# A float32 SwiGLU projection by seven block products, with eleven modulation chunks moved to the down projection

### What is the reference?

```python
# first_block: one layer, T = 512 tokens, D_MODEL = 1024, D_FF = 2816, all float32
mod = c_act @ w_ada[l] + b_ada[l]                  # six vectors of 1024
...                                                # attention, added to x
h2 = rmsnorm(x, g_ffn[l]) * (1.0 + sc2) + sh2
gate, up = jnp.split(h2 @ w_gu[l], 2, axis=-1)
x = x + ga2 * ((jax.nn.silu(gate) * up) @ w_down[l])
# then rmsnorm by g_final, and second_block:
mod = c_act @ mod_w[l] + mod_b[l]                  # shift, scale, gate
h = rmsnorm_2(x, norm_g[l]) * (1.0 + scale[:, None, :]) + shift[:, None, :]
u = h @ w_in[l]
...                                                # convolution, LRU, output projection
```

### What does the change do?

The first two pairs of chunks are multiplied as before. From the third on, a gate chunk and the up chunk of the same columns are taken as one product with 2x2 blocks: A11 and A12 are the low and high k halves of the gate chunk, the same halves of the up chunk are A21 and A22, and the normed activations are cut into 2x2 blocks of k half by token half. Seven products of half the k steps (four) by half the tokens (256) replace eight, for each of two tiles of 128 rows, so a round is 14 products of 12 matmuls of 256 columns where it was 96 matmuls of 512. The four sums of activations are made once. The weight sums S1 = A21+A22, S2 = S1-A11, S3 = A11-A21, S4 = A12-S2 are made anew in each of the nine rounds, S3 on GpSimd, the others on VectorE from a copy of A21 that ScalarE puts in PSUM; each then gets its high part on ScalarE and its low part on VectorE or GpSimd. The products' sums are gathered in PSUM, with copies by ScalarE and additions by VectorE. The stage of the up chunk is loaded again when GpSimd has made the low part of A22. The silu products are stored unsplit and split in four-tile pieces near the end. The eleven modulation chunks of the loop are now computed in the down projection, with the five that were there.

```diff
...
-C_DOWN = C_GU + 2 * (D_FF // NCOL)
+PLAIN = 2
+ROUNDS = D_FF // NCOL - PLAIN
+C_DOWN = C_GU + 2 * PLAIN
...
-ADA_LATE = [ADA_DOWN] + list(range(ADA_OUT, ADA_LOOP))
+ADA_LATE = list(range(ADA_OUT, ADA1 + ADA2))
+LATE_BUFS, LATE_ACCS = 5, 6
+LATE_LOADS = {2: range(0, 5), 3: (5,), 4: (6, 7), 5: (8, 9), 6: (10,), 7: (11, 12), 8: (13, 14), 9: (15,)}
+LATE_BETWEEN = {0: 5, 2: 6, 4: 5}
...
-LATE_AFTER = {(0, 1, 1): (0, 1), (0, 2, 0): (2, 3), (0, 2, 1): (4,)}
+LATE_AFTER = {(0, 2, 0): (0, 1), (0, 2, 1): (2, 3), (1, 0, 0): (4,), (1, 0, 1): (5,), (1, 1, 0): (6,), (1, 1, 1): (7,),
+              (1, 2, 0): (8,), (1, 2, 1): (9,), (2, 0, 0): (10,), (2, 0, 1): (11,), (2, 1, 0): (12,), (2, 1, 1): (13,),
+              (2, 2, 0): (14,), (2, 2, 1): (15,)}
...
+            def gate_stage_free(r):
+
+                sp.wait_ge(s_sadd, r * PER_SUM + SUM0)
+                sp.wait_ge(s_diff, r + (DIFF0 + 1))
+
+            def up_stage_free(r):
+
+                sp.wait_ge(s_blo, r * PER_PART + PART0)
+
+            for r in range(ROUNDS - 1):
+                gate_stage_free(r)
+                sp.dma_start(w_stage[b_gate][:], w_cols(a["w_gu"], 0, KD, r * NCOL + (PLAIN + 1) * NCOL)).then_inc(s_stage[b_gate], 16)
+                up_stage_free(r)
+                sp.dma_start(w_stage[b_up][:], w_cols(a["w_gu"], 0, KD, r * NCOL + (D_FF + (PLAIN + 1) * NCOL))).then_inc(s_stage[b_up], 16)
...
+            def block_lo(dst, src):
+
+                nc.gpsimd.tensor_tensor(dst[:, high_k, :], src, dst[:, low_k, :].bitcast(F32), ALU.subtract).then_inc(s_blo, 1)
+
+            def weight_parts(r, parts):
+
+                for part in parts:
+                    if part == 2:
+                        pool.wait_ge(s_stage[b_up], r * 16 + UP_STAGE0)
+                        nc.gpsimd.tensor_tensor(w_diff[:], w_stage[b_gate][:, low_k, :], w_stage[b_up][:, low_k, :], ALU.subtract).then_inc(s_diff, 1)
+                        continue
+                    q = {0: 1, 1: 2, 3: 3, 4: 4}[part]
+                    pool.wait_ge(s_bhi, r * PER_PART + q)
+                    src = {0: w_stage[b_gate][:, high_k, :], 1: w_stage[b_gate][:, low_k, :], 3: w_diff[:],
+                           4: w_stage[b_up][:, high_k, :]}[part]
+                    block_lo((w_a12, w_a11, None, w_s3, w_a22)[part], src)
+
+            weight_parts(0, (0, 1))
+            for q, (dst, src) in enumerate(((t_1, h_sum[:, low_k, low_t]), (t_2, h_sum[:, high_k, high_t]))):
+                pool.wait_ge(s_shi, T_HI[q])
...
+            with pool.Fori(1, ROUNDS) as r:
+                weight_parts(r, range(5))
+            lo_loop(C_DOWN, C_IN2 + 4)
             for n in range(C_IN2 + 4, first_y):
                 lo(n, n % 2)
...
+            def product(dst, w, m, rhs, opens, count=1):
+
+                ms = slice(m * P, (m + 1) * P)
+                for k in range(HK):
+                    wh, wl, rh, rl = w[:, k, ms], w[:, HK + k, ms], rhs[0][:, k, :], rhs[1][:, k, :]
+                    pe.matmul(dst, wh, rh, start=(opens and k == 0), stop=False, skip_group_check=True)
+                    pe.matmul(dst, wh, rl, start=False, stop=False, skip_group_check=True)
+                    mm = pe.matmul(dst, wl, rh, start=False, stop=(k == HK - 1), skip_group_check=True)
+                mm.then_inc(s_prod, count)
+
+            def first_products(r):
+
+                pe.wait_ge(s_blo, r * PER_PART + (PART0 - 3) if not isinstance(r, int) or r else 1)
+                if not isinstance(r, int):
+                    pe.wait_ge(s_u2, r * PER_COPY + (COPY0 + 3 - PER_COPY))
+                product(bank_c, w_a12, 0, b_21, True)
+                pe.wait_ge(s_blo, r * PER_PART + (PART0 - 2) if not isinstance(r, int) or r else 2)
+                if not isinstance(r, int):
+                    pe.wait_ge(s_cv, r * PER_CV + (CV0 + 3 - PER_CV))
+                product(bank_a[0], w_a11, 0, b_11, True)
+
+            def round_products(r, last=False):
+
+                pe.wait_ge(s_blo, r * PER_PART + 4)
+                pe.wait_ge(s_slo, r * PER_SUM + 1)
+                product(bank_b[0], w_s1, 0, b_t1, True)
+                pe.wait_ge(s_slo, r * PER_SUM + 3)
+                pe.wait_ge(s_cv, r * PER_CV + 1)
+                product(bank_a[0], w_s2, 0, b_t2, False)
+                pe.wait_ge(s_u2, r * PER_COPY + COPY0)
+                product(bank_c, w_a12, 1, b_21, True)
+                product(bank_a[1], w_a11, 1, b_11, True)
+                pe.wait_ge(s_blo, r * PER_PART + (PART0 - 1))
+                pe.wait_ge(s_u2, r * PER_COPY + (COPY0 + 2))
+                product(bank_a[0], w_s3, 0, b_t3, False)
+                pe.wait_ge(s_slo, r * PER_SUM + 2)
+                pe.wait_ge(s_cv, r * PER_CV + CV0)
+                product(bank_b[1], w_s1, 1, b_t1, True)
+                pe.wait_ge(s_slo, r * PER_SUM + 4)
+                pe.wait_ge(s_cv, r * PER_CV + (CV0 + 1))
+                product(bank_a[1], w_s2, 1, b_t2, False)
+                pe.wait_ge(s_blo, r * PER_PART + PART0)
+                pe.wait_ge(s_cv, r * PER_CV + (CV0 + 2))
+                product(bank_a[0], w_a22, 0, b_t4, False)
+                pe.wait_ge(s_slo, r * PER_SUM + 5)
+                product(bank_b[0], w_s4, 0, b_22, False)
+                pe.wait_ge(s_u2, r * PER_COPY + (COPY0 + 5))
+                product(bank_a[1], w_s3, 1, b_t3, False)
+                if not last:
+                    first_products(r + 1)
+                pe.wait_ge(s_cv, r * PER_CV + (CV0 + 6))
+                product(bank_a[1], w_a22, 1, b_t4, False)
+                pe.wait_ge(s_slo, r * PER_SUM + 6)
+                product(bank_b[1], w_s4, 1, b_22, False)
+
+            pe.wait_ge(s_up, 2 * PLAIN + 1)
+            first_products(0)
+            with pe.Fori(0, ROUNDS - 1) as r:
+                round_products(r)
+            round_products(ROUNDS - 1, last=True)
...
+            def copy_up_low(r, m):
+
+                if m == 0:
+                    act.wait_ge(s_stage[b_up], r * 16 + UP_STAGE0)
+                if not isinstance(r, int):
+                    act.wait_ge(s_slo, r * PER_SUM + (m - 1))
+                nc.scalar.activation(bank_v[m][:].rearrange("p (k c) -> p k c", k=HK), w_stage[b_up][:, low_k, m * P:(m + 1) * P],
+                                     ACT.Copy).then_inc(s_sv, 1)
+
+            def block_hi(dst, src):
+
+                nc.scalar.activation(dst[:, low_k, :], src, ACT.Copy).then_inc(s_bhi, 1)
...
+            def gate_hi(r, half):
+
+                if half == 0:
+                    act.wait_ge(s_stage[b_gate], r * 16 + GATE_STAGE0)
+                block_hi((w_a12, w_a11)[half], w_stage[b_gate][:, (high_k, low_k)[half], :])
...
+            def copy_block(dst, b, done):
+
+                act.wait_ge(s_prod, done)
+                nc.scalar.activation(dst, bank[b][:, 0:HT], ACT.Copy).then_inc(s_u2, 1)
+
+            def low_silu(m, made, count=1):
+
+                act.wait_ge(s_cv, made)
+                nc.scalar.activation(gate_half[m], gate_half[m], ACT.Silu).then_inc(s_sg, count)
+
+            def high_silu(m, made):
+
+                act.wait_ge(s_cv, made)
+                b = bank[BLOCK_BANK[m][1]][:, 0:HT]
...
+            def act_round(r, last=False):
+
+                at = r * PER_PROD
+                made = r * PER_CV
+                added = r * PER_SUM
+                copy_block(up_half[0], BLOCK_BANK[0][1], at + (PROD0 + 1))
+                copy_block(u2_half[0], BLOCK_BANK[0][0], at + (PROD0 + 2))
+                if not last:
+                    copy_up_low(r + 1, 0)
+                    copy_up_low(r + 1, 1)
+                copy_block(p2_half[1], SHARED_BANK, at + (PROD0 + 3))
+                if not last:
+                    gate_hi(r + 1, 0)
+                    act.wait_ge(s_prod, at + (PROD0 + 4))
+                    gate_hi(r + 1, 1)
+                low_silu(1, made + (CV0 + 1))
+                copy_block(up_half[1], BLOCK_BANK[1][1], at + (PROD0 + 6))
+                copy_block(u2_half[1], BLOCK_BANK[1][0], at + (PROD0 + 7))
+                if not last:
+                    weight_sum_hi(0, 0, added + (SUM0 + 1))
+                    weight_sum_hi(0, 1, added + (SUM0 + 2))
...
+                    low_silu(0, made + (CV0 + 8))
+                    act.wait_ge(s_prod, at + (PROD0 + 13))
+                    block_hi(w_a22, w_stage[b_up][:, high_k, :])
+                    act.wait_ge(s_prod, at + (PROD0 + 14))
+                    weight_sum_hi(2, 0, added + (SUM0 + 5))
+                else:
+                    hi_part(C_DOWN, C_DOWN % 2, stage_uses(C_DOWN))
+                    for q in (2, 3):
+                        nc.scalar.activation(ff_hi[:, 4 * q:4 * q + 4, :], ff[:, 4 * q:4 * q + 4, :], ACT.Copy).then_inc(s_ffhi, 1)
+                    hi_part(C_DOWN + 1, (C_DOWN + 1) % 2, stage_uses(C_DOWN + 1))
+                    nc.scalar.activation(ff_hi[:, 16:20, :], ff[:, 16:20, :], ACT.Copy).then_inc(s_ffhi, 1)
...
```

(163 more changed lines are left out.)

330 lines of the change are left out of this document (206 added, 124 removed).

### What does the profiler show before the change?

The page is one execution under the profiler, slowest core; times in us unless marked ns, Lnnn a source line. Parts: engine busy times, 40 slices in busy tenths (PEclk is TensorE's granted clock), DMA queues, the critical chain, the costliest instruction groups (busy, mean ns, idle before and its releaser), DMA issues.

```text
span 1046.3 us, 13984 instructions
## 1 busy us (share of the span) xinstructions
PE 1029.7 (98%) x5166; PEld 831.4 (79%) x5166; DVE 669.7 (64%) x1268; ACT 431.6 (41%) x601; POOL 471.6 (45%) x176
## 2 busy tenths in 40 slices
PE   7999999999999999999999999999999999999997
PEld 5687786767888888888888888888887778888886
DVE  6367997786776223323248223599999999886322
ACT  4244325884353212112233322444536888362232
POOL 0034342692424543534533544356774766733440
PEclk9999999999999999999999999999999999999999
DMA  9994231140326344454365233225231223323212
GB/s 327 349 285 136 81 111 51 43 163 1 121 81 201 120 137 144 130 175 136 120 203 180 83 108 111 81 81 155 86 96 65 81 81 97 105 81 113 89 41 80
DMA packets 127250, 128.90 MB, mean 123 GB/s; under 512 B 3552, under 2 KB 125280, under 8 KB 127200
## 3 DMA queue, kind: packets, MB, share of 16 engines
q1 hardware_dynamic: 125952, 127.38, 37.6%
q10 hardware_dynamic: 1248, 0.86, 0.3%
HBM read 126.13 MB, written 2.10 MB: 123 GB/s over the span
## 4 chain that ended last, share of the span: by engine, by line
PE 90%; DVE 3%; DMA 2%; ACT 1%; SPq 1%; POOL 1%; issue 1%; DVEq 0%; ACTq 0%
PE bank L734 22%; PE bank L736 22%; PE bank L735 22%; PE bank L1079 2%; PE bank L1050 2%; PE bank L922 2%; PE bank L1306 1%; PE bank L1308 1%; PE bank L1307 1%; PE bank L746 1%; PE bank L748 1%; PE bank L747 1%; DMA ada_stage<-in_w_ada 1%; PE bank L1264 1%; POOL w_lo L608 1%; PE bank L940 1%
## 5 line engine op out<-in xcount | busy, mean ns | idle before, releaser
L608 POOL TENSOR_TENSOR w_lo<-w_stage,w_hi 128x2048 fp32r<-128x2048 f32 x77 | 368.3, 4783 | 478.6 <-ACT w_hi L1377 478.6
L734 PE MATMUL bank<-act_hi,w_hi 128*128 128x512 f32 x832 | 329.2, 396 | 0.0
L736 PE MATMUL bank<-act_hi,w_lo 128*128 128x512 f32 x832 | 323.9, 389 | 0.0
L735 PE MATMUL bank<-act_lo,w_hi 128*128 128x512 f32 x832 | 323.8, 389 | 0.0
L1377 ACT ACTIVATE w_hi<-w_stage 128x2048 fp32r<-128x2048 f32 x78 | 149.3, 1914 | 234.5 <-PE bank L736 210.4
L734 PEld LDWEIGHTS bank<-act_hi,w_hi 128*128 128x128 f32 x832 | 156.3, 188 | 37.8 <-issue 4.9
L735 PEld LDWEIGHTS bank<-act_lo,w_hi 128*128 128x128 f32 x832 | 156.3, 188 | 32.9 <-issue 1.4
L736 PEld LDWEIGHTS bank<-act_hi,w_lo 128*128 128x128 f32 x832 | 156.2, 188 | 32.8
L2309 DVE SCALAR_TENSOR_TENSOR bank<-v_pad,vcol,bank 128x512 f32<-128x512 f32 x208 | 138.2, 746 | 0.0
L736 PE MATMUL bank<-ff_hi,w_lo 128*128 128x512 f32 x176 | 69.3, 394 | 0.0
L734 PE MATMUL bank<-ff_hi,w_hi 128*128 128x512 f32 x176 | 69.0, 392 | 0.0
(11 more groups left out here) (352 smaller groups left out, 1659.7 us busy)
## 6 DMA issues: line engine op xcount, KB each, us to landing
w_stage<-in_w_in SPq DMA_DIRECT2D x29, 1024.0 KB, 5.2
w_stage<-in_w_gu SPq DMA_DIRECT2D x22, 1024.0 KB, 5.2
ada_stage<-in_w_ada SPq DMA_DIRECT2D x20, 1024.0 KB, 11.6
w_stage<-in_w_out SPq DMA_DIRECT2D x12, 1024.0 KB, 5.1
ada_stage<-in_mod_w SPq DMA_DIRECT2D x12, 1024.0 KB, 5.4
w_stage<-in_w_down SPq DMA_DIRECT2D x8, 1024.0 KB, 5.1
late_stage<-in_w_ada SPq DMA_DIRECT2D x4, 1024.0 KB, 9.5
w_stage<-in_pw_w SPq DMA_DIRECT2D x4, 1024.0 KB, 5.1
```

Of the source, the lines that this page charges most:

```text
L608: nc.gpsimd.tensor_tensor(w_lo[b][:], w_stage[b][:], w_hi[b][:].bitcast(F32), ALU.subtract).then_inc(s_lo, 1)
L734: pe.matmul(dst, wh, rhs_hi(k), start=(first and k == 0), stop=False)
L735: pe.matmul(dst, wh, rhs_lo(k), start=False, stop=False)
L736: mm = pe.matmul(dst, wl, rhs_hi(k), start=False, stop=(last and k == n_k - 1))
```

### What were the times without the change?

| what | before |
|---|---|
| time, median of 3 runs | 1048.07 us |
| profiled execution's span | 1046.3 us |
| TensorE busy | 1029.7 us (98%), 5166 matmuls |
| VectorE, ScalarE, GpSimd busy | 669.7, 431.6, 471.6 us |
| one modulation step of 128x256 on VectorE | 490 ns |
| 334 to 531 us (loop of the gate and up projection): TensorE, VectorE, ScalarE, GpSimd busy | 197.00, 63.71, 44.30, 84.25 us |
| 541 to 666 us (down projection): TensorE, VectorE | 124.83, 53.60 us |
| granted TensorE clock in both stretches | 1.00 |

### What did the forecast say?

TensorE was taken to bound the kernel. Nine rounds at about 205 us for 200 before, plus 5 us of modulation matmuls and some 3 us for their late start, added some 12 us: 1059 us, range 1040 to 1069.

### Did it help?

New time over old: 1.0344, so slower.

The kernel after takes 1085.43 us (median of 4 runs, 1080.31 to 1086.33) beside 1048.07 us for the kernel before: a ratio of 1.0344, 95% interval 1.0321 to 1.0368, slower by 37 us. The profiled executions' spans are 1084.3 and 1046.3 us, 38.0 us apart.

A forecast was written before the change was run, and what follows sets the result against it.

The forecast's parts named there:

- A round's matmuls: Gate and up projection: 168 matmuls 0.12 us apart need 20.2 us, 2.0 less than a pair; 18 us over nine rounds.
- The chain behind the load: From a round's thirteenth product to the next round's seventh: 12.5 us against 10.1 us of TensorE work, a 2.4 us wait.
- The round with its wait: Gate and up projection: TensorE waits 2.4 us a round, so a round takes about 22.6 us.
- The start of the rounds: Ahead of the block rounds: some 7 us of waiting while the first sums are made.
- The moved modulation: Down projection: eleven chunks' matmuls add 5 us, and some 3 us because the chunks start only after the late splits.
- The sum: Nine rounds: seven intervals of 22.7, two of 20.2, less two products, plus 7 us: about 205 us for 200 before.
- The rival: Up chunk's stage reloaded soon enough, rounds at 20.2 us, modulation and start-up costs left: 1036 us; chance of faster 0.21.

The follow-up runs named there:

- the split load: Kernel after, with the up chunk's load split and the half that ScalarE copies issued early with the gate chunk's load: 1049.22 us, 1.0008 of before.

### Why the forecast had the direction and the wait right, and the time wrong

The main cause of the slower time is a wait in each of eight rounds and the half clock that follows seven of these waits. A round is the 14 products of one gate and one up chunk. The stage of the up chunk comes free only when GpSimd has made the low part of its last block, A22; the 1 MB load then takes 5.1 us, and the output copy that TensorE needs stands in ScalarE's list behind two copies that need this load. TensorE waited 19.9 us in the eight rounds. With the output copy put first and nothing else changed, the kernel took 1060.3 us in place of 1085.4; with the copied half of the chunk loaded early, 1049.2 us, and no such wait was left in the rounds. The forecast of 1059 us (range 1040 to 1069) missed by 26 us.

- **A round's matmuls.** Forecast: 20.2 us in place of 22.2. Measured: 19.49 us once nothing waits, as the matmuls start 0.116 us apart and not 0.12. Over nine rounds this pays 25 us, not 18. Of the 2.7 us a round, 0.46 are the two modulation matmuls that only move to the down projection; the block products themselves save 2.3.
- **The chain behind the load.** Forecast: 12.5 us from the thirteenth product to the seventh of the next round, with 10.1 us of work for TensorE in between, so a wait of 2.4 us a round. Measured: 2.3 to 2.5 us in seven rounds and 3.3 us in the first. This step held.
- **The round with its wait.** This step failed. It said that a round is the matmuls at full pace plus the wait, 22.6 us. It was 23.76 us, though the matmuls were cheaper than forecast. After seven of the eight waits the granted clock was 0.51 for some 3.4 us, that is the lower level of 1.2 GHz, and about 17 matmuls started 0.21 us apart in place of 0.116. In the gate and up projection 144 matmuls ran so, which cost 14 us; about 120 of them, some 11 us, were behind these seven waits. With twenty unread matmuls put into each wait, and the wait itself left, the clock stayed at 1.00 from 388 to 530 us, and the kernel took 1074.1 us, 11 us less. The Trainium skill, "TensorE: Matmul & The Clock Gate", section "HAM oscillation — how this bites in real kernels", describes a loop in which each wait for a load starts the next stretch at half clock. The trace agrees behind seven of the eight waits, with 0.51, and not behind the first, where the clock stayed at 1.00.
- **The start of the rounds.** Forecast: 7 us. Measured: 3.5 us for the low part of the last plain up chunk, 5.7 us ahead of the first block product, 2.4 us of half clock after that, and about 1 us more than usual in the first round's wait, 12.6 us in all.
- **The end of the rounds.** The forecast has no term for it, which is a part of the failed sum. TensorE waited 1.9 us in the last round and 3.5 us for the first low part of the down projection, and the clock was 0.57 for the 4 us after that, a loss of 1.7 us. Before, there was no wait at this place.
- **The moved modulation.** Forecast: 5 us for the sums on TensorE, and 3 us for asking too early. Measured: with the eleven chunks left out the kernel with the split load took 1043.7 us in place of 1049.2, so 5.5 us, which held. The wait was 2.4 us and the half clock behind it 1.7 us. That the 3 us came near is in part luck: VectorE began the chunks 24 us behind the last product and not 15, and TensorE asked for the fourth 37 us behind it and not within 30. With the split load there was no wait at this place. Asking one or two tiles later did not help (1084.4 us), because the wait moved to a down chunk whose high part stands behind the same backlog of VectorE.
- **The sum.** Seven rounds of 22.7 us, two of 20.2 and 7 us of start, less two products of 1.44, are 203.4 us, where the forecast says 205. The two products are no saving, as those that the last round lacks are done ahead of the first: TensorE does 648 matmuls more than before, which is nine whole rounds. And the wait came in eight rounds, not seven. Each of these is worth 3 us or less.

The ledger of the 38 us between the spans: matmuls -25, waits in the eight rounds +20, waits ahead of and at the end of the rounds +11, half clock in the gate and up projection +14, in the down projection waits +6, half clock +3 and modulation sums +5, and 2 us by which the stages ahead of the change ran longer in this execution. These add up to 36; the other 2 us are not assigned.

The rival, free rounds and 1036 us, was not what happened. By the forecast's own terms (rounds of 20.2 us, 7 us of start, 5 and 3 us for the modulation) it would have been about 1042 us. The run with the split load shows that free rounds can be had, and that they bring 1049.2 us, as the edges cost more than the rival had counted.

### What carries over to other kernels?

When fewer matmuls are bought with sums and copies on other engines, look at each in-order list for an operation that waits for a load and stands ahead of one that TensorE needs. Moving one copy ahead of such an operation was worth 25 us here, and loading the needed half of a chunk sooner 36 us. Price a repeated wait with the slow matmuls behind it, not alone: 2.4 us of waiting cost 4 us in seven of eight rounds. Count the start and the end of a new loop as terms of their own; they were 20 us here, most of the 25 us that the nine rounds saved.

### What did the runs show of the hardware?

**The clock after a short pause.** A pause of 2.6 to 2.7 us between matmul starts was followed, in the last seven of the eight rounds with a wait, by a fall of the clock from 1.00 to 0.51. With the output copy first, waits of 0.3 to 0.5 us a round left it at 1.00. The length of the pause alone does not decide: one of 3.57 us in the first round left the clock at 1.00, and one of 3.85 us ahead of 331.7 us did so too, while a pause of 3.84 us at the same place was followed by 0.50 in the run with the split load. The windows behind the last two, in the kernel after and then with the split load:

```profile
331.70:335.10 3.40, 3.36 (x15) 2.77 (x16) 1.07 (x1) 1.06 (x1) 3.40 (x2) 1.00 0.67 218
```

```profile
331.50:337.00 5.50, 5.46 (x13) 4.32 (x14) 1.06 (x1) 1.56 (x2) 5.50 (x2) 0.50 0.59 191
```

What else decides was not tried, so a single pause can be priced only up to the slow matmuls that may follow it.

**VectorE behind GpSimd.** Two subtractions whose operands both lie in SBUF ended only after the GpSimd operation that ran beside them. The timeline of VectorE, then of GpSimd, in the kernel after:

```profile
321.68 5.62 DVE L2485 TENSOR_TENSOR normed_sum<-normed_sum 128x1024 f32<-128x1024 f32 x1 [3.57 <-POOL normed_sum L745]
...
327.22 5.55 DVE L2485 TENSOR_TENSOR normed_sum<-normed_sum 128x1024 f32<-128x1024 f32 x1
...
338.54 3.56 DVE L2485 TENSOR_TENSOR normed_sum<-normed_sum 128x1024 f32<-128x1024 f32 x2
```

```profile
317.03 9.19 POOL L745 TENSOR_TENSOR normed_sum<-act_hi,act_lo 128x2048 f32<-128x2048 f32 x2
326.17 5.51 POOL L653 TENSOR_TENSOR w_lo<-w_stage,w_hi 128x2048 fp32r<-128x2048 f32 x1
```

The two took 5.6 us each, ending about 1.1 us after a GpSimd operation had ended; two of the same size at 338.5 us took 3.56 us together, with GpSimd idle from 339.75 us on. The low part on GpSimd took 5.51 us in place of 4.62. In the down projection a split of 128x1024 on VectorE took 5.65 us, with GpSimd busy, and one of 128x2048 2.29 us without it. This slowed the start of the rounds and the late splits; how much of the 5.7 us wait it explains was not tried. The Trainium skill, "SBUF — State Buffer", section "Who interferes with whom", says that a VectorE instruction with two SBUF inputs contends with a GpSimd instruction that reads SBUF; these rows agree. The loop's sums have one operand in PSUM and kept 0.69 us for 128x512.
